# The mixer pass of a two-layer encoder with rows kept in place in two sets, the pool projection folded into the output weights, and a new order of its steps

## Time and profile before

| what | before |
|---|---|
| time, median of 3 runs | 3230.26 us (3229.96 to 3231.22) |
| the profiled execution's own time | 3234.62 us |
| its span, slowest core | 3233.1 us |
| busy over the span | TensorE 98%, VectorE 67%, ScalarE 44%, GpSimd 21% |
| chain that ended last | TensorE 89%, VectorE 3%, issue 2%, DMA 2% |
| granted TensorE clock | 0.97 to 1.00 of 2.4 GHz in every stretch looked at |
| pass A, from the first matmul to the last convolution | about 27 us to 423 us |
| DMA busy share in the 40th parts of the span in pass A | 0.8 to 0.9 |

### The profile page before, as it was taken

One profiled execution on the slowest core, in us unless ns is written; L12 is line 12 of the kernel. 1 busy time (PEld: TensorE's weight loads), 2 busy tenths in 40 slices (PEclk: granted clock), 3 DMA queues, 4 the chain that ended last, 5 costly groups with the idle time before them and its releaser, 6 DMA issues.

```text
span 3233.1 us, 59024 instructions; the slowest of 8 cores (3216.7 to 3233.1 us)
## 1 busy us (share of the span) xinstructions
PE 3167.2 (98%) x19000; PEld 1454.6 (45%) x19000; DVE 2170.8 (67%) x3499; ACT 1435.4 (44%) x2188; POOL 679.6 (21%) x774
## 2 busy tenths in 40 slices
PE   7999999999999999999999999999999999999998
PEld 3444444444444444444455454444444444444443
DVE  4778684856648567484588888888557476485675
ACT  4556542433324234242777777763223232242331
POOL 5665702122021220220000000002121120211212
PEclk9999999999999999999999999999999999999999
DMA  8899989789898997796555555459557366474561
GB/s 154 163 173 178 184 219 255 208 195 230 202 243 210 207 239 218 219 221 177 172 170 166 172 183 170 158 178 314 167 167 220 130 178 181 168 215 133 177 205 63
DMA packets 210378, 612.87 MB, mean 190 GB/s; under 512 B 112144, under 2 KB 112400, under 8 KB 167824
## 3 DMA queue, kind: packets, MB, share of 16 engines
q1 hardware_dynamic: 202608, 541.81, 54.5%
q0 software_dynamic: 7472, 67.29, 16.4%
HBM read 558.88 MB, written 138.94 MB: 216 GB/s over the span
## 4 chain that ended last, share of the span: by engine, by line
PE 89%; DVE 3%; issue 2%; DMA 2%; ACT 1%; SPq 1%; DVEq 0%; POOL 0%; POOLq 0%; ACTq 0%
PE psb L333 37%; PE psb L499 18%; PE psb L518 12%; PE psb L341 11%; PE psb L432 2%; PE psb L477 2%; DMA ring<-wc 1%; PE psb L487 1%; PE psb L613 1%; PE psb L618 1%; PE psb L658 1%; PE psb L385 1%; PE psb L664 1%; SPq L1473 1%; DMA ring<-wsrc 1%
## 5 line engine op out<-in xcount | busy, mean ns | idle before, releaser
L333 PE MATMUL psb<-xb,ring 128*128 128x512 bf16 x6368 | 1380.8, 379 | 9.0 <-DMA ring<-wc 5.6
L333 PEld LDWEIGHTS psb<-xb,ring 128*128 128x128 bf16 x6368 | 622.3, 98 | 762.6 <-issue 13.8
L823 ACT ACTIVATE cb<-psb,zero,vec 128x512 f32<-128x512 f32 x352 | 274.1, 779 | 836.9 <-PE psb L333 834.3
L499 PE MATMUL psb<-ring,gbuf 128*128 128x512 bf16 x2640 | 572.2, 379 | 0.6 <-DVE ple L1129 0.6
L499 PEld LDWEIGHTS psb<-ring,gbuf 128*128 128x128 bf16 x2640 | 258.2, 98 | 312.3 <-issue 1.6
L939 DVE TENSOR_TENSOR R<-R,psb 128x512 f32<-128x512 f32 x128 | 83.2, 679 | 462.4 <-PE psb L499 445.4
L894 ACT ACTIVATE Pt<-psb,zero 128x1024 bf16<-128x1024 f32 (+3 forms) x312 | 330.0, 1080 | 68.7 <-PE psb L618 67.0
L815 ACT ACTIVATE ge<-cb,vec 128x512 f32<-128x512 f32 x352 | 254.3, 722 | 226.4 <-DVE cb L1067 226.3
L1324 POOL TENSOR_TENSOR rs<-mv,epst 128x1 f32<-128x1 f32 x128 | 39.6, 309 | 1486.7 <-DVE mv L947 1486.7
L1355 POOL TENSOR_TENSOR R<-R,alpha_t 128x1024 f32<-128x1024 f32 x64 | 149.5, 2355 | 767.6 <-DMA R<-res 767.5
L1064 DVE SCALAR_TENSOR_TENSOR cb<-psb,vec,cb 128x511 f32<-128x511 f32 x352 | 263.8, 749 | 48.5 <-ACT gh L827 15.6
(11 more groups left out here) (129 smaller groups left out, 3241.2 us busy)
## 6 DMA issues: line engine op xcount, KB each, us to landing
ring<-wc SPq DMA_DIRECT2D x304, 1024.0 KB, 7.2
res<-R SPq DMA_DIRECT2D x96, 512.0 KB, 9.0
R<-res SPq DMA_DIRECT2D x96, 512.0 KB, 11.9
wc<-wsrc POOLq DMA_DIRECT2D x44, 1024.0 KB, 16.4
zrow<-zn SPq DMA_DIRECT2D x96, 256.0 KB, 10.6
ring<-wc SPq DMA_DIRECT2D x32, 768.0 KB, 17.4
X<-xN SPq DMA_DIRECT2D x32, 512.0 KB, 16.5
out<-R SPq DMA_DIRECT2D x31, 512.0 KB, 3.7
```

Of the source, the lines that this page charges most:

```text
L333: i = pe.matmul(ps[b], lhsT=w[:, kc * 512 + col:kc * 512 + col + 128], rhs=src[:, kc, :], start=kc == 0, stop=kc == 7)
L499: i = pe.matmul(ps[bs[tb]], lhsT=gbuf[:, j, tb * 128:tb * 128 + 128], rhs=slot(L)[:, j8 * 512:j8 * 512 + 512], start=j == 0, stop=j == NFF ...
L823: act.activation(out=cb[j % 3][:, :], in_=ps[b], func=AF.Identity, bias=zero[:, :], scale=vcol(dw, 2 * NFF + j)).then_inc(*c_act.up((s, t, ...
```

```diff
@@ -150,20 +148,22 @@
     rs = [alloc("rs%d" % i, [1], F32) for i in range(4)]
     low = off[0]
-    ycat = alloc("ycat", [8, T], BF16)
+    ycat = alloc("ycat", [4, T], BF16)
+    dbuf = [alloc("dbuf%d" % i, [4, T], BF16) for i in range(2)]
     hbuf = alloc("hbuf", [4, T], F32)
-    zb = [alloc("zb%d" % i, [T], BF16) for i in range(2)]
-    z2b = [alloc("z2b%d" % i, [T], BF16) for i in range(2)]
+    zb = [alloc("zb%d" % i, [T], BF16) for i in range(4)]
+    z2b = [alloc("z2b%d" % i, [T], BF16) for i in range(4)]
     mean_sb = alloc("mean_sb", [T], F32)
...
@@ -220,6 +219,7 @@
     units = [(t, p, i) for t in range(NT) for p in range(8) for i in range(5 if t else 4)]
     unit_at = {u: n for n, u in enumerate(units)}
     lastu = lambda t: 4 if t else 3
+    rows_of = lambda s, t: X if s == "A" and t % 2 == 0 else R
     summed = lambda t, p: 0 < t and (t < NT - 1 or p < 6)
     twos = [(t, p, k) for t in range(NT) for p in range(8) if summed(t, p) for k in range(2)]
...
@@ -299,7 +299,7 @@
         to_convert = (list(range(W_B, W_B + WG)) + list(range(W_K, W_D + DN)) + [W_D + WG, W_D + WG + 1, NBLK + 1] + list(range(W_D + DN, W_D + WG)))
         conv_index = {blk: i for i, blk in enumerate(to_convert)}
-        EARLY = 17
+        EARLY, ASIDE = 17, 4
         def converted(blk):
...
+            def a_groups(t, ms):
+                x = xb[nxb("A", t) % 2]
+                if t == 0 and ms[0] == 0:
+                    LA[W_A] = acquire(W_A)
+                for m in ms:
+                    feature_group(("a", t, m), R6, slot(LA[W_A]), m * 128, x)
+                if t == NT - 1 and ms[-1] == 3:
+                    release(LA[W_A], ("a", t, 3))
+
             def replicate(t, j):
-                for q in range(4):
-                    b = open_bank(("rp", t, j, q), R6)
-                    pe.wait_ge(*B.emptied(("val", t, j)))
-                    for s in range(4):
-                        i = pe.matmul(ps[b][32 * s:32 * s + 32, :], lhsT=ident[:, 32 * q:32 * q + 32],
-                                      rhs=glu_ext[:, j, 27 + s:539 + s], start=True, stop=True, skip_group_check=True,
-                                      tile_position=(0, 32 * s))
-                    i.then_inc(B.full[b], 1)
-
-            def wout(t, pool, also=None):
+                pe.wait_ge(*B.emptied(("val", t, j)))
+                bs = [open_bank(("rp", t, j, q), R6) for q in range(4)]
+                for s in range(4):
+                    for q in range(4):
+                        r = slice(32 * q, 32 * q + 32)
+                        i = pe.matmul(ps[bs[q]][32 * s:32 * s + 32, :], lhsT=ident4[r, :], rhs=glu_ext[r, j, 27 + s:539 + s],
+                                      start=True, stop=True, skip_group_check=True, tile_position=(32 * q, 32 * s))
+                        if s == 3:
+                            i.then_inc(B.full[bs[q]], 1)
+
+            def fold():
+
+                for h in range(2):
+                    LA[W_OUT + h] = acquire(W_OUT + h)
+                pe.wait_ge(*pw_dve.at("poolw"))
+                for h in range(2):
+                    for g in range(4):
+                        b = open_bank(("fold", h, g), R6)
+                        pe.matmul(ps[b], lhsT=poolw[:, g * 128:(g + 1) * 128],
+                                  rhs=slot(LA[W_OUT + h])[:, g * 512:g * 512 + 512], start=True,
+                                  stop=True).then_inc(B.full[b], 1)
+
+            def wout(t, pool, stats_of=None):
                 if t == 0:
-                    LA[W_OUT] = acquire(W_OUT)
-                    LA[W_OUT + 1] = acquire(W_OUT + 1)
+                    for h in range(2):
+                        for g in range(4):
+                            pe.wait_ge(*B.emptied(("fold", h, g)))
                 for g in range(4):
-                    pe.wait_ge(*B.emptied(("pw", t, g)))
+                    pe.wait_ge(*mix_pool.at((t, g, "d")))
                 for j in range(4):
                     pe.wait_ge(*ycat_act.at((t, j)))
                 for tb in range(4):
+                    cols = slice(tb * 128, tb * 128 + 128)
                     for h in range(2):
-                        token_group(("A", t, "z", tb, h), pool, ycat, tb, slot(LA[W_OUT + h]))
-                    if also is not None:
-                        replicate(also, tb)
+                        b = open_bank(("A", t, "z", tb, h), pool)
+                        for kc in range(8):
+                            x = dbuf[t % 2][:, kc, cols] if kc < 4 else ycat[:, kc - 4, cols]
+                            i = pe.matmul(ps[b], lhsT=x, rhs=slot(LA[W_OUT + h])[:, kc * 512:kc * 512 + 512], start=kc == 0,
+                                          stop=kc == 7)
...
@@ -433,17 +460,6 @@
                                           rhs=glu4[:, j, q, 4 * k:4 * k + 512], start=k == 0, stop=k == 7,
                                           skip_group_check=True, tile_position=(0, 32 * q))
                     i.then_inc(B.full[b], 1)
-                    if j:
-                        cstats(t, j - 1)
-
-            def pool_proj(t):
-                for g in range(4):
-                    b = open_bank(("pw", t, g), R6)
-                    if t == 0 and g == 0:
-                        pe.wait_ge(*c_cast[0].at("poolw"))
-                    pe.wait_ge(*mix_pool.at((t, g, "d")))
-                    pe.matmul(ps[b], lhsT=poolw[:, g * 128:(g + 1) * 128], rhs=dbuf[:, g, :], start=True,
-                              stop=True).then_inc(B.full[b], 1)
...
@@ -709,20 +725,21 @@
                 return before
             pe.wait_ge(*set_dve.at("set"))
-            pe.wait_ge(*c_cast[1].at("ident"))
+            pe.wait_ge(*c4_cast.at("ident4"))
             for t in range(NT):
-                win(t)
+                gate_val(t, (0, 1, 2))
+                replicate(t, 0)
+                gate_val(t, (3,))
+                replicate(t, 1)
+                a_groups(t, (0, 1))
+                replicate(t, 2)
+                a_groups(t, (2, 3))
+                replicate(t, 3)
+                if t == 1:
+                    fold()
+                conv(t)
                 if t:
                     wout(t - 1, R6, t)
-                else:
-                    for j in range(4):
-                        replicate(t, j)
-                if t:
-                    pool_proj(t)
-                conv(t)
-                if t == 0:
-                    pool_proj(t)
-            cstats(NT - 1, 3)
             for t in range(NT):
                 ffn("B", t)
...
@@ -752,56 +769,73 @@
             def conv_silu(t, j):
...
-                                   scale=vcol("pool_scale", g)).then_inc(B.free[b], 1)
-
-            def mixer0(t):
-                if t:
-                    conv_stats(t - 1)
-                for m in range(4):
+            def take_fold():
+                for h in range(2):
+                    for g in range(4):
+                        b, n = B.of(("fold", h, g))
+                        act.wait_ge(B.full[b], n + 1)
+                        act.activation(out=ring[3 + h][:, g * 512:g * 512 + 512], in_=ps[b], func=AF.Identity,
+                                       bias=zero[:, :]).then_inc(B.free[b], 1)
+
+            def take_a(t, ms):
+                for m in ms:
                     b, n = B.of(("a", t, m))
                     act.wait_ge(B.full[b], n + 1)
                     if t:
                         act.wait_ge(*mix_pool.at((t - 1, m, "halo")))
                     act.activation(out=a_ext[:, m, 15:527], in_=ps[b], func=AF.Identity, bias=zero[:, :]).then_inc(B.free[b], 1)
-                for j in range(4):
-                    if t and j:
...
+                for q in range(4):
+                    b, n = B.of(("rp", t, j, q))
                     act.wait_ge(B.full[b], n + 1)
-                    if j >= 2:
-                        act.wait_ge(*B.emptied(("val", t, j - 2)))
-                    act.activation(out=th[j % 2][:, :], in_=ps[b], func=AF.Tanh, bias=zero[:, :],
-                                   scale=0.5).then_inc(B.free[b], 1)
+                    if t and j == 0 and q == 0:
+                        act.wait_ge(*glu4_dve.at(t - 1))
+                    act.activation(out=glu4[:, j, q, 28:540], in_=ps[b], func=AF.Identity, bias=zero[:, :]).then_inc(B.free[b], 1)
+
+            def gate_tanh(t, j):
+                b, n = B.of(("gate", t, j))
+                act.wait_ge(B.full[b], n + 1)
+                if j >= 2 or t:
+                    act.wait_ge(*B.emptied(("val", t, j - 2) if j >= 2 else ("val", t - 1, j + 2)))
+                act.activation(out=th[j % 2][:, :], in_=ps[b], func=AF.Tanh, bias=zero[:, :],
+                               scale=0.5).then_inc(B.free[b], 1)
+
+            def mixer0(t):
+                for j in range(3):
+                    gate_tanh(t, j)
+                take_copies(t, 0)
+                gate_tanh(t, 3)
+                take_copies(t, 1)
+                if t == 1:
```

(174 more changed lines are left out.)

91 lines of the change are left out of this document (39 added, 52 removed).

## The result

| what | before | after |
|---|---|---|
| time, median | 3230.84 us (3229.96 to 3231.22) | 3248.37 us (3245.71 to 3262.54) |
| ratio, 95% interval | | 1.0061 (1.0049 to 1.0074) |
| span of the slowest core in the profile | 3233.1 us | 3244.2 us |
| its mean granted TensorE clock | 0.999 | 0.991 |
| TensorE busy in the whole span | 3167.2 us | 3149.2 us |

The change makes the kernel 0.6% slower, although TensorE is busy 18 us less. The ratio is one of means; between the medians lie 17.5 us, or 0.54%. All times and ratios here leave out executions in which the cores of one die ran longer at a lower clock.

What follows compares the result with a forecast made beforehand. Pass A was taken as bound by TensorE. Gains of 22 (steady tiles), 12 (replicate) and 4 us (idle time in first and last tile), less 2 for the fold, gave 36 us, so 3194 us, between 3174 and 3216 in 8 of 10 cases.

Steps and rivals of the forecast that it cites:

- TensorE's work per tile: Pass A, one steady tile: the matmuls and steps left on TensorE sum to 47.6 us, 3.1 less than before.
- a cheaper `replicate`: Pass A's replicate steps: overlapping 32-row tiles save something; half was taken, 1.5 us in each of eight tiles, 12 us.
- the forecast's good case: Replicate steps in pass A: if their 32-row tiles overlap in the array, 3.9 us per tile become about 1.
- Over seven tiles this gives 22: Pass A: the 3.1 us saved on TensorE per tile, over seven tiles, give 22 us.
- the folding: Cost term: the fold adds eight matmuls once, with their waits about 2 us.
- The DMA share of 0.94: Pass A, named against the gain: DMA engines already at 0.94 with the tile now shorter; no size given.
- The counter-case: Saturated DMA makes pass B's first tile wait for down and gate weights beyond pass A's saving: near 3245 us; slower 0.07.

## Why the prediction was wrong

3194 us was forecast, 36 us less than before; 3248.37 us was measured, 17.5 us more by the medians (ratio 1.0061). The main cause of the slowdown is the new schedule of weight conversions, which puts four of them into pass B's first tile. The kernel before with nothing changed but the schedule took 1.0054 times its time, 17.5 us more; the changed kernel with its four late conversions moved back to tiles 6 and 7 took 0.9998. Why the forecast gain did not come either is a second matter: with the old schedule the new order still took 1.0019 times the time before. There the DMA engines come in, which were nearly full before the change.

- **TensorE's work per tile: right, with some luck.** The forecast counted 47.6 us for a steady tile, less 1.5 us for a cheaper `replicate`, so 46.1; the tile takes 46.2 us in place of 50.7 on the slowest core. Two errors of about 1 us cancel in it. The `replicate` steps saved 2.4 us a tile, not 1.5 (four times 0.37 us in place of 0.98), and the rest took 44.7 us in place of the 43.7 counted. The Trainium skill, "TensorEngine Tiling (Array Packing)", section Tile-to-Partition Mapping, counts 16 tiles of 32 by 32, and its section Key Properties says that different tiles can execute in parallel. The trace agrees in direction: the step became 2.6 times as fast, not the four times of the forecast's good case.
- **"Over seven tiles this gives 22": failed in tile 1, and in the tile between the sixth and the seventh convolution.** From the first convolution to the second the changed kernel takes 50.6 us on its slowest core, though the new order has no output projection there; a steady tile without one is 46.2 - 13.8 = 32.4 us, and 2 us were allowed for the folding. TensorE waits 5.5 us for the second input tile, which comes at 56 us; before the change it had work until 58.6 us and did not wait for it. It waits 3.7 us for ScalarE, and after each of these waits 16 matmuls took about 6 us in place of 3.6. The folding itself takes 5.1 us. About 15 us are lost so in every variant of the new order, with the conversions left out too (48.8 us). That is two fifths of the 36 us. The second slow interval, 57.7 us by the median of the cores, costs 11 us more; with the 17 conversions spread evenly over tiles 1 to 7 it took 47.8, and with 13 of them left out 46.2.
- **The move of the conversions was priced at nothing: the step that turned the sign.** No term of the sum stands for the four conversions that now fall into pass B's first tile. Two of them and the two casts of the gate weights are issued within 2.5 us of each other there; ring loads of 1 MB then take 37.6 us to land in place of 20.7, TensorE waits 12.8 us once, and the matmuls after it are slow. With the four moved to tiles 6 and 7 the kernel took 17 to 20 us less, though two other waits of 8 to 10 us for the first weights of that tile came in place of this one.
- **The DMA share of 0.94 was named as a risk and priced at nothing: the step that lost the gain.** Up to the end of pass B's first tile the DMA engines are busy for 503 to 521 us in the kernels with all 17 conversions, in stretches of 568 to 588 us on the slowest cores. A shorter tile moves none of that. An estimate from these numbers: to end that tile 36 us earlier than at 568 us, 517 us of DMA work would have to fit into 532, a share of 0.97, where 0.92 was the highest seen over the whole stretch. With 13 of the 17 conversions left out, the new order took 18.7 us less than the old order with the same left out, so about half of the forecast gain is there once that load is gone. The tile that lost most in pass A shows how the load delays TensorE: a store of rows took 49 us, the next load into the same rows had to wait for it and took 41, VectorE waited for the load, and TensorE for VectorE and ScalarE. But the engines were not full all the time. In the changed kernel their share is 0.10 to 0.82 from 400 to 420 us, by core, where conversions had been taken away (0.84 or more with the four moved back), and about 1.0 from 460 to 540, where they were put. What was lost is thus a matter of when the transfers are issued as well as of their sum.
- **The counter-case came nearest, and partly by luck.** It named saturated DMA and late weights in pass B's first tile and gave 3245 us, but all slower outcomes together had a chance of 0.07. It did not name the new schedule, and the weights that it expected late were the down-projection and gate weights; TensorE's waits for weights, 14.6 us in all, were for the up-projection. The Trainium skill, "DMA: Bandwidth & Descriptors", section Issuing engines are not separate DMA queues, says that transfers started by ScalarE, SyncE or GpSimd run on the same 16 DMA engines and interleave. The traces agree: with GpSimd's casts in that stretch SyncE's loads took 37.6 us in place of 20.7, and 19.4 with the four conversions moved out of it.
- **Rivals.** SyncE's loads stand behind the late stores of tile 6's rows. With three of them issued first the kernel took 1.0044 times the time before, some 5 us less than the changed kernel and within the noise, and the wait went to the next weights; the casts of the gate weights also came 25 us later in that run, so the order of these queues is not fully tested. That finishing rows one tile later is costly by itself is not borne out: with 13 conversions fewer, the stretch from the last convolution to the end of pass B's first tile was 173.9 us, where its work asks for 170.

What stays open: whether tile 1's loss goes with another order of the start-up loads or of ScalarE's layer-norm step was not tried. Nor was a schedule that puts conversions into the stretches where the DMA engines are idle. How much of the loss is the engines' time and how much the order of the queues is not separated.

## What to carry to other kernels

When a stage shows TensorE at 98% and the DMA engines at 0.9 and more, it may have two bounds a few per cent apart: divide the DMA work of the stretch, with its neighbours, by the new length before a saving on TensorE is believed. When a change carries two parts, here an order of steps and a schedule of transfers, measure each part alone. A transfer taken out of one stage is paid in the next; before it is put there, count what that stage already loads and when it is first needed, above all casting transfers issued in one burst. And a gain in the steady tile should be multiplied only by the tiles that are steady: the first was bound by start-up loads.

## What the runs showed of the hardware

In the stretch where two conversions and two other casts of 1 MB were issued within 2.5 us, ring loads of 1 MB took 37.6 us to land (median of nine), against 20.7 in the kernel before. They took 27.3 with the new schedule in the old order, and 19.4 in the new order with the four conversions moved away. Idle time of TensorE cost twice. In a stretch of 50 us with TensorE busy 42.7 us the granted clock was 0.93. After a gap of 12.8 us the next 32 matmuls took 9.66 us in place of 7.07; the granted clock was 0.50 in the first 5 us behind the gap, which is 1.2 GHz, and 0.86 from 450 to 500 us. Sixteen matmuls of 32 rows by 32 columns, spread over all tile positions, took 0.37 us, against 0.98 us for the same outputs with 128 rows.
